# Projections spread over eighteen slots of a head pair, eight kernel pieces and four gate tiles in a hybrid state-space and attention layer

### What does this kernel compute?

```python
h = rms_norm(x, norm_w)
u_a, z_a, q, k, v, z_b, g = split(h @ w_in)            # 512, 512, 1536, 512, 512, 512, 2048 columns
g_a, g_b = split(g + b_gate)
q = rope_partial(rms_norm(q, q_norm_w)); k = rope_partial(rms_norm(k, k_norm_w))   # head dimension 64
for window, dilation in ((128, 1), (512, 4), (2048, 16)):    # 8 heads each, three query sets, one k and v
    o, lse = dilated_band_attention(q_p, k, v, window, dilation)
attn = sum(softmax(lse over patterns) * o)
y_b = (attn * silu(z_b)) @ w_proj_attn
y_s = gelu(bidir_s5(u_a, ...))                          # 32 groups, 64 complex states, both directions
val, gate = split(y_s @ w_glu + b_glu)
y_a = (val * sigmoid(gate) * silu(z_a)) @ w_proj_ssm
x = x + (sigmoid(g_a) * y_a + sigmoid(g_b) * y_b) @ w_out
```

### Which lines change?

Five things at once. The projections, their norms, turns and evacuations of a head pair go by a list of slots, 0 to 17 without 10 and 14, in place of slots 0 to 15, and TensorE waits for the last evacuation before a new head pair's scores. The kernel pieces get eight tiles, laid over the value tile VA0, in place of two. The gate tiles zas get four in place of two. GpSimd issues its casts at earlier steps of the scan. SyncE loads the first two za tiles ahead of the four szr loads, and wps behind them.

```diff
+SLOTS = [t for t in range(18) if t not in (10, 14)]
...
-    M.Kall = [sb("Kall%d" % i, TMP + 1920 * i, [16, 4, 15, 16], BF16) for i in range(2)]
+    M.Kall = [sb("Kall%d" % i, VA0 + 1920 * i, [16, 4, 15, 16], BF16) for i in range(8)]
...
-    M.zas = [sb("zas%d" % i, TMP + 8192 + 2048 * i, [128, 512], F32) for i in range(2)]
+    M.zas = [sb("zas%d" % i, TMP + a, [128, 512], F32) for i, a in enumerate((0, 2048, 8192, 10240))]
...
         for u in range(8):
             Y.wait_ge(S("kall"), u + 1)
-            Y.dma_start(out=kall_d[:, 8 * (u // 2) + u % 2:8 * (u // 2) + 8:2], in_=M.Kall[u % 2][:]).then_inc(S("d_kall%d" % (u % 2)), 16)
-        Y.wait_ge(S("d_kall0"), 64)
-        Y.wait_ge(S("d_kall1"), 64)
+            Y.dma_start(out=kall_d[:, 8 * (u // 2) + u % 2:8 * (u // 2) + 8:2], in_=M.Kall[u][:]).then_inc(S("d_kall"), 16)
+        Y.wait_ge(S("d_kall"), 128)
...
         Y.wait_ge(S("c_late"), 128)
-        for nm, t, src in (("wglu", M.wglu, wglu_d), ("wps", M.wps, wps_d)):
-            Y.dma_start(out=t[:], in_=src).then_inc(S("d_" + nm), 16)
-        for i, n in enumerate((96, 80, 80)):
-            Y.wait_ge(S("d_szb%d" % i), n)
-        for i in range(2):
-            Y.wait_ge(S("d_zas%d" % i), 128)
+        Y.dma_start(out=M.wglu[:], in_=wglu_d).then_inc(S("d_wglu"), 16)
+        for i in range(4):
+            Y.wait_ge(S("d_zas%d" % i), 64)
+        load_za(0)
+        load_za(1)
         for v in range(4):
             if v:
                 Y.wait_ge(S("hbz"), v)
             Y.dma_start(out=M.szr[:], in_=szb_d[v]).then_inc(S("d_szr"), 16)
-        for n in range(16):
+        Y.dma_start(out=M.wps[:], in_=wps_d).then_inc(S("d_wps"), 16)
+        for n in range(2, 16):
             load_za(n)
...
-            if k in (19, 24, 29, 34, 39):
-                store_WA(3, (k - 19) // 5)
-            if k == 44:
+            if k in (17, 21, 25, 29, 33):
+                store_WA(3, (k - 17) // 4)
+            if k == 37:
                 rows(wglu_d, "w_glu", "c_late")
...            # w_proj_ssm 50 -> 42, w_proj_attn 56 -> 47, the four of wg 62..80 -> 52..67
-            if k == 86:
+            if k == 72:
                 rows(wo_d, "w_out", "c_late")
...            # TensorE
         for hp in range(4):
             for t in range(NG + 1):
+                if hp and t == 0:
+                    T.wait_ge(S("qkt"), 16 * hp + 16)
                 if t < NG:
                     scores(hp, t)
                 if hp < 3:
-                    if t < 16:
-                        proj(hp + 1, t)
+                    if t in SLOTS:
+                        proj(hp + 1, SLOTS.index(t))
...
-                    if 2 <= t < 18:
-                        turn(16 * (hp + 1) + t - 2)
+                    if t - 2 in SLOTS:
+                        turn(16 * (hp + 1) + SLOTS.index(t - 2))
...            # ScalarE
-                if hp < 3 and 3 <= t < 19:
-                    qk_evac(16 * (hp + 1) + t - 3)
+                if hp < 3 and t - 3 in SLOTS:
+                    qk_evac(16 * (hp + 1) + SLOTS.index(t - 3))
...
-                    if n >= 2:
-                        A.wait_ge(S("d_zas%d" % (n % 2)), 16 * (n // 2))
-                    A.activation(out=M.zas[n % 2][:], in_=ps[n % 3][:], func=AF.Copy).then_inc(S("za_ev"), 1)
+                    if n >= 4:
+                        A.wait_ge(S("d_zas%d" % (n % 4)), 16 * (n // 4))
+                    A.activation(out=M.zas[n % 4][:], in_=ps[n % 3][:], func=AF.Copy).then_inc(S("za_ev"), 1)
...
-                    if 1 <= t < 17:
-                        rstd(n + t - 1)
-                    if t < 16:
-                        square(n + t)
+                    if t - 1 in SLOTS:
+                        rstd(n + SLOTS.index(t - 1))
+                    if t in SLOTS:
+                        square(n + SLOTS.index(t))
...            # VectorE
-            if u >= 2:
-                V.wait_ge(S("d_kall%d" % (u % 2)), 16 * (u // 2))
+            if u == 0:
+                V.wait_ge(S("pv"), 48)
+                V.wait_ge(S("d_vin"), 768)
...
-                if hp < 3 and 1 <= t < 17:
-                    mean_square(16 * (hp + 1) + t - 1)
-                    rotate(16 * (hp + 1) + t - 1)
+                if hp < 3 and t - 1 in SLOTS:
+                    mean_square(16 * (hp + 1) + SLOTS.index(t - 1))
+                    rotate(16 * (hp + 1) + SLOTS.index(t - 1))
...
-                if hp < 3 and 1 <= t < 17:
-                    normalise(16 * (hp + 1) + t - 1)
+                if hp < 3 and t - 1 in SLOTS:
+                    normalise(16 * (hp + 1) + SLOTS.index(t - 1))
```

More of the change, by code:

```diff
@@ L472, in load_za @@
             Y.dma_start(out=M.zal[ZAL[n]][:], in_=za_d[n]).then_inc(S("d_zal%d" % (n % 2) if n < 10 else "d_zall"), 16)
-        for n in range(16):
+        Y.wait_ge(S("pq"), 64)
+        Y.wait_ge(S("v_mm"), 16)
+        Y.dma_start(out=M.wza[:], in_=wza_d).then_inc(S("d_wza"), 16)
+        Y.wait_ge(S("tr"), 64)
+        Y.wait_ge(S("pv"), 48)
+        Y.wait_ge(S("d_ut"), 16)
+        Y.dma_start(out=M.UTr[:].rearrange("p g c -> p (g c)"), in_=ut_d).then_inc(S("d_ssm"), 16)
+        for u in range(8):
+            Y.wait_ge(S("kall"), u + 1)
+            Y.dma_start(out=kall_d[:, 8 * (u // 2) + u % 2:8 * (u // 2) + 8:2], in_=M.Kall[u][:]).then_inc(S("d_kall"), 16)
+        Y.wait_ge(S("d_kall"), 128)
+        for t in range(8):
+            Y.dma_start(out=M.Wt[16 * t:16 * t + 16].rearrange("p g (t h) -> p g t h", t=8),
+                        in_=kall_d[:, :, 7 - t:15 - t, :]).then_inc(S("d_ssm"), 16)
+        Y.wait_ge(S("c_late"), 128)
+        Y.dma_start(out=M.wglu[:], in_=wglu_d).then_inc(S("d_wglu"), 16)
[3 more added lines that the diff above has]
+        load_za(1)
+        for v in range(4):
+            if v:
+                Y.wait_ge(S("hbz"), v)
+            Y.dma_start(out=M.szr[:], in_=szb_d[v]).then_inc(S("d_szr"), 16)
+        Y.dma_start(out=M.wps[:], in_=wps_d).then_inc(S("d_wps"), 16)
+        for n in range(2, 16):
             load_za(n)
@@ L646, in gpsimd_program @@
                 w_in_cols(wza_d, 512, 512, "c_wa3")
-            if k in (19, 24, 29, 34, 39):
-                store_WA(3, (k - 19) // 5)
-            if k == 44:
+            if k in (17, 21, 25, 29, 33):
+                store_WA(3, (k - 17) // 4)
+            if k == 37:
                 rows(wglu_d, "w_glu", "c_late")
-            if k == 50:
+            if k == 42:
                 rows(wps_d, "w_proj_ssm", "c_late")
-            if k == 56:
+            if k == 47:
                 rows(wpa_d, "w_proj_attn", "c_late")
-            if k in (62, 68, 74, 80):
-                i = (k - 62) // 6
+            if k in (52, 57, 62, 67):
+                i = (k - 52) // 5
                 w_in_cols(wg_d[i], (4096, 5120, 4608, 5632)[i], 512, "c_late")
-            if k == 86:
+            if k == 72:
                 rows(wo_d, "w_out", "c_late")
@@ L1245, in scalar_program @@
                     A.wait_ge(S("za_mm"), n + 1)
-                    if n >= 2:
-                        A.wait_ge(S("d_zas%d" % (n % 2)), 16 * (n // 2))
-                    A.activation(out=M.zas[n % 2][:], in_=ps[n % 3][:], func=AF.Copy).then_inc(S("za_ev"), 1)
+                    if n >= 4:
+                        A.wait_ge(S("d_zas%d" % (n % 4)), 16 * (n // 4))
+                    A.activation(out=M.zas[n % 4][:], in_=ps[n % 3][:], func=AF.Copy).then_inc(S("za_ev"), 1)
                     A.wait_ge(S("za_ev"), n + 1)
-                    A.dma_start(out=za_d[n], in_=M.zas[n % 2][:]).then_inc(S("d_zas%d" % (n % 2)), 16)
+                    A.dma_start(out=za_d[n], in_=M.zas[n % 4][:]).then_inc(S("d_zas%d" % (n % 4)), 16)
                 if hp < 3:
@@ L1475, in k_evac @@
             V.wait_ge(S("k_mm"), u + 1)
-            if u >= 2:
-                V.wait_ge(S("d_kall%d" % (u % 2)), 16 * (u // 2))
-            V.tensor_copy(out=M.Kall[u % 2][:, :, 0:7, :], in_=pbw[:, :, 0:7, :])
-            V.tensor_copy(out=M.Kall[u % 2][:, :, 8:15, :], in_=pf[:, :, 1:8, :])
+            if u == 0:
+                V.wait_ge(S("pv"), 48)
+                V.wait_ge(S("d_vin"), 768)
+            V.tensor_copy(out=M.Kall[u][:, :, 0:7, :], in_=pbw[:, :, 0:7, :])
+            V.tensor_copy(out=M.Kall[u][:, :, 8:15, :], in_=pf[:, :, 1:8, :])
             V.wait_ge(S("dm"), u + 1)
@@ L1482, in k_evac @@
             V.wait_ge(S("dm"), u + 2)
-            tt(M.Kall[u % 2][:, :, 7, :], pbw[:, :, 7, :], M.Ktmp[u % 2][:], ALU.add).then_inc(S("kall"), 1)
+            tt(M.Kall[u][:, :, 7, :], pbw[:, :, 7, :], M.Ktmp[u % 2][:], ALU.add).then_inc(S("kall"), 1)
         for hp in range(4):
             for t in range(NG + 2):
-                if hp < 3 and 1 <= t < 17:
-                    mean_square(16 * (hp + 1) + t - 1)
-                    rotate(16 * (hp + 1) + t - 1)
+                if hp < 3 and t - 1 in SLOTS:
+                    mean_square(16 * (hp + 1) + SLOTS.index(t - 1))
```

(1 more changed line is left out.)

### What does the profiler show before the change?

One profiled execution on the slowest core, in us unless ns is written; L12 is line 12 of the kernel. 1 busy time (PEld: TensorE's weight loads), 2 busy tenths in 40 slices (PEclk: granted clock), 3 DMA queues, 4 the chain that ended last, 5 costly groups with the idle time before them and its releaser, 6 DMA issues.

```text
span 834.5 us, 18492 instructions; the slowest of 8 cores (821.2 to 834.5 us)
## 1 busy us (share of the span) xinstructions
PE 718.6 (86%) x5707; PEld 407.9 (49%) x5785; DVE 481.3 (58%) x873; ACT 412.0 (49%) x838; POOL 485.1 (58%) x947
## 2 busy tenths in 40 slices
PE   1556899999998999799869978699998998999986
PEld 1534567344555665555644545456443443443432
DVE  3499653774789578858975535473732432332432
ACT  4688766664677468757864455446420120220220
POOL 0199999999999999999999999600000000000000
PEclk9999999887887789999987998999999999999999
DMA  5948457315564245666768291347501402304204
GB/s 174 255 156 159 48 60 137 140 46 65 62 86 89 24 61 86 134 95 92 105 110 221 79 221 40 114 140 226 205 1 50 152 2 81 122 0 127 76 1 151
DMA packets 108663, 87.45 MB, mean 105 GB/s; under 512 B 78336, under 2 KB 93016, under 8 KB 106712
## 3 DMA queue, kind: packets, MB, share of 16 engines
q1 hardware_dynamic: 80088, 65.27, 28.7%
q0 software_dynamic: 25504, 16.52, 15.1%
q10 hardware_dynamic: 2976, 4.49, 1.6%
HBM read 83.66 MB, written 33.54 MB: 140 GB/s over the span
## 4 chain that ended last, share of the span: by engine, by line
PE 68%; DVE 8%; ACT 8%; issue 7%; DMA 7%; ACTq 1%; SPq 1%; DVEq 0%
PE ps L310 67%; ACT PT L1241 2%; DMA za_d<-zas 2%; DVE xnb L1314 2%; DMA xin<-x 1%; DVE HB L1308 1%; DMA ldt<-ssm_log_dt 1%; DMA szr<-szb_d 1%; ACT rden L1219 1%; DVE nst L1321 1%; ACT rden L1218 1%; DVE qbf L1308 1%; DMA out<-xres 1%; ACT sq L1074 1%; DMA vtok<-VA 0%
## 5 line engine op out<-in xcount | busy, mean ns | idle before, releaser
L310 PE MATMUL ps<-WA,xnT 128*128 128x512 bf16 (+1 forms) x987 | 158.6, 315 | 23.5 <-DVE qbf L1308 14.5
L310 PEld LDWEIGHTS ps<-WA,xnT 128*128 128x128 bf16 x1024 | 81.4, 103 | 91.9 <-issue 59.0
L310 PE MATMUL ps<-xnT,wg 128*128 128x512 bf16 x502 | 115.0, 379 | 0.6
L1301 ACT ACTIVATE sga<-ps,bias 128x512 f32<-128x512 f32 x32 | 22.0, 687 | 140.5 <-PE ps L310 140.4
L1241 ACT ACTIVATE PT<-ps 128x1024 bf16<-128x1024 f32 (+2 forms) x64 | 61.2, 957 | 37.8 <-PE ps L310 37.1
L310 PEld LDWEIGHTS ps<-xnT,wg 128*128 128x128 bf16 x512 | 50.0, 98 | 60.7 <-issue 0.5
L1308 DVE TENSOR_TENSOR PT<-PT,s_band 128x1024 bf16<-128x1024 bf16 (+2 forms) x64 | 52.3, 817 | 46.7 <-ACT PT L1241 46.4
L508 POOL TENSOR_TENSOR SX<-SUE,PRE 128x64 bf16<-128x64 f32 x127 | 72.1, 568 | 0.3 <-POOL NEWR L508 0.2
L310 PE MATMUL ps<-wo,mixT 128*128 128x512 bf16 x252 | 61.9, 408 | 11.1 <-DVE mixT L1308 10.9
L310 PE MATMUL ps<-QKT 64*128 64x128 bf16 (+3 forms) x624 | 50.3, 289 | 20.3 <-ACT PT L1241 16.7
L508 POOL TENSOR_TENSOR PRD<-M,NEWR 128x128 f32<-128x128 f32 x127 | 62.8, 495 | 0.1
(11 more groups left out here) (186 smaller groups left out, 1488.2 us busy)
## 6 DMA issues: line engine op xcount, KB each, us to landing
xin<-x SPq DMA_DIRECT2D x16, 512.0 KB, 5.7
xres<-x SPq DMA_DIRECT2D x16, 512.0 KB, 4.1
out<-xres SPq DMA_DIRECT2D x16, 512.0 KB, 4.8
VA<-vtok SPq DMA_DIRECT2D x64, 64.0 KB, 4.2
wg_d<-w_in POOLq DMA_DIRECT2D x4, 1024.0 KB, 9.6
za_d<-zas ACTq DMA_DIRECT2D x16, 256.0 KB, 2.9
zal<-za_d SPq DMA_DIRECT2D x16, 256.0 KB, 3.2
wg<-wg_d SPq DMA_DIRECT2D x4, 1024.0 KB, 13.6
```

The costliest lines, as they stand in the source:

```text
L310: return T.matmul(out, lhsT, rhs, start=start, stop=stop, skip_group_check=True)
L1301: A.activation(out=M.sga[n % 2][:], in_=pt[:], func=AF.Sigmoid, bias=M.bgate[:, k:k + 1]).then_inc(S(kind), 1)
```

### How fast was the old version?

| what | value |
|---|---|
| median of 3 runs | 840.82 us |
| the profiled execution's own time | 835.58 us |
| its span (slowest core; others from 821.2) | 834.5 us |
| TensorE busy | 718.6 us (86%) |
| VectorE busy | 481.3 us (58%) |
| ScalarE busy | 412.0 us (49%) |
| GpSimd busy | 485.1 us (58%) |
| chain that ended last, TensorE's share | 68% |
| the same, share of DMA | 7% |

### What did the forecast say?

TensorE was taken to bound the kernel nearly everywhere, with VectorE and ScalarE close behind in attention. Savings of 4 + 5 + 3 = 12 us from a middle of 838 us gave 826 us, range 815 to 840 us.

### Faster or slower?

The edit cost 0.61% of the run time.

Changed kernel: median 839.81 us (835.73 to 896.91, 22 runs); kernel before, run again beside it: median 836.07 us (827.54 to 878.68, 22 runs). The ratio of the undisturbed runs is 1.0061, with a 95% interval of 1.004 to 1.0082: slower by 0.6%, where 826 us and a gain had been forecast. The profiled execution spans 839.0 us on its slowest core.

The account below looks back on a forecast made before the run.

Parts of the forecast that it names:

- the gate tiles: Attention stage: four tiles instead of two hide ScalarE's waits for zas stores, saving an estimated 4 us of TensorE's time.
- the earlier za loads: Before the first gate product: the 3.99 us load ending the chain goes, with nearly all of TensorE's 6.3 us wait: 5 us.
- the slots: Attention projections: spreading them evens VectorE's load, 1 us for each of three head pairs, 3 us of the 21.4 us wait.
- the kernel pieces: Eight kernel pieces, counted with the earlier casts: they free waits that TensorE does not show, 0 us.
- ceiling: Second block of outputs needs the scan: at most some 12 us can be had ahead of it; nothing behind changes.
- The bad case: 848 us if late turns and the qkt wait stall head pairs and earlier casts collide with value reorderings, losing scan slack.

### Why was the prediction wrong?

The forecast was 826 us, 12 us less than before: 4 us from the gate tiles, 5 from the earlier za loads, 3 from the slots, nothing from the kernel pieces, with a ceiling at the end of the scan. Measured were 839.81 against 836.07 us.

The main cause of the outcome: the changed kernel brings TensorE earlier to the second block of state-space outputs, which needs the whole scan on GpSimd. On seven of eight cores it then waited 5.0 to 12.5 us, its granted clock fell to 0.50 and stayed there for some 30 us of steady work; before, three of eight cores had this slow clock. Two cores whose last scan states were cast at the same 542.5 us ended at 837.8 us (waited 12.5 us, clock 0.50) and at 823.8 us (kept busy by extra matmuls, clock 1.00). With three of the six operations of a step left out of the last 16 steps of the scan, the changed kernel took 823.85 instead of 839.81 us (1.2% less than the kernel before in place of 0.6% more), and the kernel before 826.91 us (1.0% less). The intervals of these two overlap, so the times alone do not show that the scan's end is the whole of the 0.6%; the traces, with eight cores of each kernel, show where the time went (slow clock: 0.50 for over 10 us behind the start of the second block):

| kernel | second block starts, us | from there to the end, us | cores with the slow clock | time, ratio to before |
|---|---|---|---|---|
| before | 542.7 | 285.0 | 3 | 1 |
| changed | 541.0 | 290.8 | 7 | 1.0061 |
| before, shorter scan | 537.4 | 280.2 | 0 | 0.9900 |
| changed, shorter scan | 533.4 | 281.7 | 1 | 0.9879 |
| changed, extra matmuls | 544.7 | 283.8 | 2 | 1.0026 |
| changed, old casts | 541.9 | 283.3 | 2 | 1.0039 |
| changed, shorter scan, old slots | 533.5 | 288.2 | 6 | 0.9967 |
| changed, old slots | 542.1 | 291.7 | 8 | 1.0078 |

The extra matmuls are 44 of 128x512 just ahead of TensorE's wait for the scan; old casts and old slots mean that these alone were put back as before the change. The second and third columns are means of the eight cores of one traced execution; the ratio is of the slowest core's time over many, so the columns do not add up to it. The change brought the second block 1.7 us forward and made what follows 5.8 us longer. In all these traces, the 28 cores with the slow clock for 27 us or more took 289.6 to 294.8 us from the second block to the end, 291.6 in the mean; the 31 without it took 278.4 to 284.4 us, 280.2 in the mean: 11 us for the clock.

**The ceiling.** The prediction said that the scan limits the gain to some 12 us and that nothing behind that point changes. This is the step that failed, in three ways. The wait itself lowers the clock of the work behind it, at 11 us in the mean. The room was misread and taken from one core: 547.25 us is not the start of the second block, which came at 550.15 us on that core, 15.5 us behind the scan's end, and the other cores had 0.2 to 16.5 us, six of the eight less than 9 us. The core read was late for a reason of its own: its granted clock was 0.87 in the first three head pairs, which took 241.5 us, against 226.2 to 234.6 us on six others. And the end of the scan moves: it took 333.2 us in the mean of the cores before and 337.9 us after. In the changed kernel one step of the scan (without a cast) took 2.4 us alone and 3.15 us once VectorE's gate products ran at the same time, which they now do for 16.5 us in place of 4.1 us; the four cores, in two kernels, whose scan was over before the first gate product had the shortest ones, 329.2 to 331.2 us. The page "SBUF — State Buffer" of the Trainium skill, under "Who interferes with whom", says that a VectorE operation with two inputs in SBUF contends with a GpSimd operation that reads SBUF; these rows agree. With the casts put back to their old steps the scan took 335.4 us, as expected from the 8.6 us of gate products beside it there; the time was 838.34 us all the same.

**The gate tiles, 4 us, and the kernel pieces, 0.** The first was right in mechanism and near in size, the second wrong, and together they were far too small. The first to the last evacuation of the sixteen gates took 62.1 us before and 52.5 us after in the mean of the cores, and the last head pair, from its first to its last exponential, 75.6 and 64.5 us (medians 76.7 and 63.6). These 11 us are three things of about the same size. TensorE's wait for the exponentials there fell from 7.8 to 4.7 us, which is the term of the gate tiles; ScalarE's waits for the gate stores, 6.3 to 16.9 us before, are gone. TensorE's wait for the kernel pieces, behind VectorE's wait for their stores, was 3.4 to 7.3 us on six of eight cores before, 4.0 us in the mean, and is gone: the prediction put it at nothing because the one core it read was one of the two without it. And TensorE's granted clock in this head pair rose from 0.87 to 0.95, its busy time falling from 62.3 to 58.3 us. No run took the two kinds of tile apart.

**The za loads ahead of the szr loads, 5 us.** Wrong. TensorE's wait for gate products was 6.3 us on the slowest core before and is 4.7 us now; over the cores it is 4.9 and 4.8 us in the mean. VectorE makes four products of HB with szr before its first gate product, and these wait for one another through the single szr tile:

```profile
504.82 1.99 DVE L1310 TENSOR_TENSOR HB<-HB,szr 128x2048 bf16<-128x2048 bf16 x1
510.25 1.29 DVE L1310 TENSOR_TENSOR HB<-HB,szr 128x2048 bf16<-128x2048 bf16 x1 [3.43 <-DMA szr<-szb_d]
514.86 1.33 DVE L1310 TENSOR_TENSOR HB<-HB,szr 128x2048 bf16<-128x2048 bf16 x1 [3.32 <-DMA szr<-szb_d]
521.15 1.45 DVE L1310 TENSOR_TENSOR HB<-HB,szr 128x2048 bf16<-128x2048 bf16 x1 [4.95 <-DMA szr<-szb_d]
522.52 0.80 DVE L1310 TENSOR_TENSOR szt<-szt,zal 128x512 f32<-128x512 f32 x1
```

This is VectorE in the changed kernel (start us, us, idle before in brackets). Its waits for szr sum to 11.7 us, and to 11.8 us before. The fourth product of the kernel before:

```profile
537.40 1.23 DVE L1308 TENSOR_TENSOR HB<-HB,szr 128x2048 bf16<-128x2048 bf16 x1 [3.89 <-DMA szr<-szb_d]
```

The za load that had stood ahead of the gate product ran from 534.00 us for 3.99 us, beside this wait: it was only the last of two loads side by side, and taking it away left the other, of the same length. No run put the order of the loads back alone.

**The slots, 3 us.** Of the wrong sign. Moving the projections was to cut TensorE's wait for the scaled projections by 3 us; in the mean of the cores it rose from 21.9 to 27.9 us, and with the old slots put back it was 22.2 us. The three head pairs with projections took 78.9, 76.7 and 75.8 us before and 80.4, 77.8 and 78.7 us after (medians), 5.5 us more together; with the projections put back in their old slots and the scan shortened they went from 79.3, 77.3 and 78.6 to 77.4, 76.3 and 76.7 us. The new wait ahead of a head pair cost nothing: the first slots behind it got no longer. The emptied eleventh slot did not get shorter: in the second head pair it took 3.8 us before and 4.6 us after, in the median. The projection had filled time in which TensorE otherwise waits for ScalarE and VectorE, and without it the clock often fell inside the slot. The eleventh slot of the second head pair in the changed kernel, by stretches of 1.0 to 1.3 us (busy us and instructions of TensorE, its weight loads, VectorE, ScalarE and GpSimd, then the granted clock, the DMA share and GB/s), then its products (start us, us):

```profile
313.40:314.40 1.00, 1.00 (x20) 0.93 (x20) 0.90 (x4) 0.74 (x2) 1.00 (x2) 0.66 0.89 139
314.40:315.40 1.00, 1.00 (x19) 0.99 (x18) 1.00 (x2) 0.84 (x3) 1.00 (x3) 0.50 0.18 27
315.40:316.70 1.30, 1.30 (x13) 0.88 (x12) 0.72 (x2) 0.00 (x0) 1.30 (x4) 0.50 0.29 46
```

```profile
314.41 1.06 PE L311 MATMUL ps<-PW,VA 128*128 128x32 bf16 x16
...
315.28 1.47 PE L311 MATMUL ps<-PT,VA 128*128 128x64 bf16 x9
```

and the same products in the kernel before, on the same core:

```profile
312.61 0.63 PE L310 MATMUL ps<-PW,VA 128*128 128x32 bf16 x16
...
313.08 0.83 PE L310 MATMUL ps<-PT,VA 128*128 128x64 bf16 x9
```

The same sixteen and nine matmuls took 1.06 and 1.47 us in place of 0.63 and 0.83 us. This slot is no exception. In the four kernels with the new slots the clock was lowered in 64 of the 96 eleventh slots, which then took 4.9 us in the mean, against 3.5 us in the other 32; in the four kernels with the old slots it was lowered in 2 of 96, and the slot took 3.9 us. The slots that took the two projections grew by 0.5 and 0.8 us, and the one behind them by 0.5 to 0.8 us. The loss of the slots did not set the measured time: with the old slots and all else of the change the kernel took 839.24 us, since what they gave went into longer waits for the scan, 7.1 to 20.5 us on all eight cores.

**The bad case that was named**, 848 us through late turns, the new wait and colliding casts, was not what happened either: TensorE came to the second block earlier than before, not later, and the time was lost behind it.

### What carries over to other kernels?

Before an engine is made faster ahead of a meeting point with another, ask not only how much room there is on one core but what happens once the room is used up: here arriving 5 to 12 us too early cost more than arriving in time, because TensorE's clock fell in the wait. Read the room, and every wait that a term is priced by, on all cores: the slowest core of one execution can be slow for a reason of its own. Look for the first instruction that needs the other engine's result, not for the piece of the chain that stands near it. And expect the other engine's end to move when more work is pressed beside it. Work that fills TensorE's waits for other engines is not a load to be spread out, and a load that ends a chain is worth what the next one beside it leaves.

### What did the runs show of the hardware?

The granted clock stayed at 0.50 for long while TensorE was busy almost without a gap. On core 0 of the changed kernel (stretch, its length, busy us and instructions of TensorE, its weight loads, VectorE, ScalarE and GpSimd, then the granted clock, the DMA share and GB/s):

```profile
520.00:526.80 6.80, 5.00 (x12) 1.80 (x13) 6.31 (x9) 2.53 (x4) 6.80 (x14) 0.50 0.32 89
526.80:533.60 6.80, 4.47 (x20) 1.84 (x19) 6.43 (x9) 3.81 (x7) 6.80 (x13) 1.00 0.41 116
533.60:543.80 10.20, 0.00 (x0) 0.01 (x1) 5.32 (x8) 1.58 (x3) 9.97 (x22) 0.50 0.27 77
543.80:574.60 30.80, 29.46 (x354) 18.66 (x355) 5.16 (x8) 6.22 (x10) 0.00 (x0) 0.50 0.23 67
```

Behind a wait of 4.5 us for a gate product (517.3 to 521.8 us) the clock was back at 1.00 after 5 us, under matmuls of 512 columns. Behind the wait of 12.5 us for the scan it stayed at 0.50 (1.2 of 2.4 GHz) for the whole 30.8 us of the second block and what follows it, matmuls of 128 columns for the most part, though TensorE was busy for 29.46 us of them. 31 of the 64 cores traced ran the same work at 1.00 throughout.

All 23 waits of 3.0 to 20.5 us for the scan's last states, in all traces, were followed by 0.50 behind them. Waits of 1.0 to 1.9 us just ahead of the second block went either way: 0.50 behind them on five cores, 1.00 on three (waits of 1.4, 1.4 and 1.5 us). So what the clock does behind a short wait was not found out here. That the clock falls in a wait is also what the page "TensorE: Matmul & The Clock Gate" of the Trainium skill describes under "HAM oscillation — how this bites in real kernels"; the clock rows around the scan's end agree.
